# Reordering the head and the third stage of a streaming encoder layer on eight cores

## The edit

The head computes j = 0 and j = 1 on block 0 first (twelve sections), then j = 0 and j = 1 on block 1. Sections 4 to 9 are issued before tiles 4 and 5; tiles 4 to 7 wait for the landing of sections 6, 8, 9 and 10 where they waited for tile 3 and sections 1, 3 and 4. Because j = 1 on block 0 writes over the last rows of `U` and `XB`, those rows are kept in `tail_u` and `tail_x` and put back before block 1. In the third stage the second last tile's second gate half follows the last tile's transpose in both superblocks, the elementwise work of tile 2 is emitted 1.9 later in the program's schedule, chunk scalings scheduled between 64.5 and 66.7 move to 66.7, and the last piece of 256 columns is cut in two of 128.

```diff
-        def chunk_items(chunks, t0, dt_samp, dt_main):
+        def chunk_items(chunks, t0, dt_samp, dt_main, hold):
             items = []
             t = t0
             for n, c in enumerate(chunks):
                 dt = dt_samp if c.per == 8 else dt_main
                 for i in range(c.per):
-                    items.append((t, lambda c=c, i=i: c.scale(i)))
+                    items.append((hold[1] if hold[0] < t < hold[1] else t, lambda c=c, i=i: c.scale(i)))
...
-        def phase1_pieces(k):
+        def phase1_pieces(k, j):
...
-                sl, slr = section(0, 1, 0, sec)
+                sl, slr = section(0, 1, j, sec)
...
+        def keep_tail(j, k):
+            hi = k.rel + 16 + k.N
+            OP('dve', lambda e, d: d(e.tensor_copy(out=tail_u[:, j, 0:2], in_=U[:, hi - 2:hi])), reads=[ures("U", k)], writes=[res(f"tail_u{j}")])
+            OP('pool', lambda e, d: d(e.tensor_copy(out=tail_x[:, j, 0:15], in_=XB[:, hi - 15:hi])), reads=[ures("XB", k)], writes=[res(f"tail_x{j}")])
+
+        def take_tail(j, k):
+            hi = k.rel + 16 + k.N
+            OP('dve', lambda e, d: d(e.tensor_copy(out=U[:, hi - 2:hi], in_=tail_u[:, j, 0:2])), reads=[res(f"tail_u{j}")], writes=[ures("U", k)])
+            OP('pool', lambda e, d: d(e.tensor_copy(out=XB[:, hi - 15:hi], in_=tail_x[:, j, 0:15])), reads=[res(f"tail_x{j}")], writes=[ures("XB", k)])
...
-                t_fx = 10
-                OP('dve', lambda e, d: d(e.tensor_tensor(out=tap(t_fx)[:, 0:16], in0=tap(t_sw)[:, 16:32], in1=invcnt[:, jp, :], op=ALU.mult)),
-                   reads=[tres[t_sw], res("invcnt")], writes=[tres[t_fx]])
-                OP('dve', lambda e, d: d(e.tensor_tensor(out=qT[:, j, 0:16], in0=tap(t_fx)[:, 0:16], in1=XB[:, 16:32], op=ALU.subtract)),
-                   reads=[tres[t_fx], xr], writes=[ares("qT", j, k)])
+                OP('dve', lambda e, d: d(e.tensor_tensor(out=fx[:], in0=tap(t_sw)[:, 16:32], in1=invcnt[:, jp, :], op=ALU.mult)),
+                   reads=[tres[t_sw], res("invcnt")], writes=[res("fx")])
+                OP('dve', lambda e, d: d(e.tensor_tensor(out=qT[:, j, 0:16], in0=fx[:], in1=XB[:, 16:32], op=ALU.subtract)),
+                   reads=[res("fx"), xr], writes=[ares("qT", j, k)])
...
-        def o_items(f, t, lead=4.0):
+        def o_items(f, t, lead=4.0, late=0.0):
             e = t + T_O
-            return [(t - lead, f.load), (t, f.o), (e + 0.1, f.square), (e + 1.5, f.mean), (e + 1.9, f.root), (e + 2.7, f.scale),
-                    (e + 4.1, f.resid), (e + 5.5, f.cast)], e
+            return [(t - lead, f.load), (t, f.o), (e + 0.1 + late, f.square), (e + 1.5 + late, f.mean), (e + 1.9 + late, f.root), (e + 2.7 + late, f.scale),
+                    (e + 4.1 + late, f.resid), (e + 5.5 + late, f.cast)], e
...
-                put(o_items(fs[i + 2], t, 4.0 if i else -0.8))
+                put(o_items(fs[i + 2], t, *((4.0, 0.0) if i else (-0.8, 1.9))))
...
-            if tail:
-                em_items(fs[n - 2], (1,))
-                put(tr_items(fs[n - 1], t))
-                put(half_items(fs[n - 2], 1, t, False))
-            else:
-                put(half_items(fs[n - 2], 1, t, False))
-                put(tr_items(fs[n - 1], t))
-                em_items(fs[n - 2], (1,))
+            em_items(fs[n - 2], (1,))
+            put(tr_items(fs[n - 1], t))
+            put(half_items(fs[n - 2], 1, t, False))
             em_items(fs[n - 1], (0, 1), (0, 1, 2, 3))
             if not tail:
                 put(half_items(fs[n - 1], 0, t, False))
                 put(half_items(fs[n - 1], 1, t, False))
                 return items
-            for c0, w in ((0, 256), (256, 256), (512, 256), (768, 256)):
+            for c0, w in ((0, 256), (256, 256), (512, 256), (768, 128), (896, 128)):
...
-        after = {4: res("land3"), 5: ring_res[0], 6: ring_res[2], 7: ring_res[3]}
+        after = {4: ring_res[5], 5: ring_res[7], 6: ring_res[8], 7: ring_res[9]}
         tiles = [phase0_ops(tl, [after[tl.gi]] if tl.gi in after else []) for tl in sb_info[0].tiles]
         ld, sq, rt, dd, tr, hc = ([t[q] for t in tiles] for q in range(6))
-        p0, p1 = phase1_pieces(k0), phase1_pieces(k1)
+        p0, p1, q0 = phase1_pieces(k0, 0), phase1_pieces(k1, 0), phase1_pieces(k0, 1)
 
         def seq(*fns):
             def run():
@@ -1052,25 +1057,33 @@
             lambda: load_section([res("land0")]), sq[0], rt[0], load_section, dd[0], warm(5), tr[0],
             sq[1], rt[1], load_section, dd[1], hc[0], warm(2), tr[1],
             sq[2], rt[2], dd[2], hc[1], warm(2), tr[2],
-            ld[4], ld[5], sq[3], rt[3], load_section, load_section, load_section, hc[2], dd[3],
-            part(p0, 0, 256, S_XA), tr[3], hc[3], part(p0, 0, 256, S_CA), part(p0, 256, 512, S_XA, S_CA),
-            sq[4], rt[4], dd[4], ld[6], ld[7], part(p0, 0, 512, S_BA))()
+            sq[3], rt[3], *[load_section] * 6, hc[2], dd[3], ld[4], ld[5],
+            part(p0, 0, 256, S_XA), tr[3], hc[3], part(p0, 0, 256, S_CA), part(p0, 256, 512, S_XA, S_CA), part(p0, 0, 512, *secs[2:]))()
         phase1_unit(0, sb_info[0], 0, k0, pre_banks=list(range(6)), between={
-            'xa': seq(sq[5], rt[5], load_section, load_section),
-            'u': seq(dd[5], part(p0, 0, 512, S_ZA), tr[4], part(p0, 0, 512, S_XB), tr[5]),
-            'conv': seq(hc[4], hc[5], part(p0, 0, 512, S_ZB)),
-            'win': seq(sq[6], load_section, load_section, rt[6], part(p1, 512, 768, *secs[:5]))})
-        seq(dd[6], tr[6], hc[6], part(p1, 512, 768, S_ZB), part(p1, 768, 896, *secs[:3]),
-            sq[7], rt[7], load_section, load_section, dd[7], tr[7], hc[7], part(p1, 768, 896, *secs[3:]), part(p1, 896, 1024, *secs))()
+            'xb': seq(*[load_section] * 3, ld[6], part(q0, 0, 512, *secs[:4]))})
+        keep_tail(0, k0)
+        phase1_unit(0, sb_info[0], 1, k0, pre_banks=list(range(6)), between={
+            'xa': seq(sq[4], rt[4]),
+            'u': seq(dd[4], tr[4], part(q0, 0, 512, S_XB), ld[7]),
+            'conv': seq(hc[4], sq[5], rt[5], dd[5], tr[5], part(q0, 0, 512, S_ZB)),
+            'v': hc[5],
+            'xb': seq(sq[6], rt[6], sq[7], rt[7]),
+            'win': seq(part(p1, 512, 768, *secs[:2]), dd[6], tr[6], part(p1, 512, 768, S_BA), dd[7], tr[7], hc[6], hc[7],
+                       part(p1, 512, 768, *secs[3:]), part(p1, 768, 1024, *secs))})
+        keep_tail(1, k0)
+        load_wgrp()
         rot['bank:0,1,2,3,4,5,6,7'] = 6
-        load_wgrp()
+        bank_state['singles'] = list(range(8))
+        for j in (0, 1):
+            take_tail(j, k0)
+            phase1_unit(0, sb_info[0], j, k1, pre_banks=list(range(6)) if j == 0 else None)
         for sbi in range(nsb):
             info = sb_info[sbi]
             bank_state['singles'] = [4, 2, 3, 5, 6, 7, 0, 1] if sbi else list(range(8))
             for j in range(8):
                 for k in info.order:
-                    if (sbi, j, k.idx) != (0, 0, 0):
-                        phase1_unit(sbi, info, j, k, pre_banks=list(range(6)) if (sbi, j, k.idx) == (0, 0, 1) else None)
+                    if sbi > 0 or j > 1:
+                        phase1_unit(sbi, info, j, k)
...
-                items += chunk_items(chunks, 21.0, 1.0, 3.0)
+                items += chunk_items(chunks, 21.0, 1.0, 3.0, (64.5, 66.7))
```

More of the change, by code:

```diff
@@ L159, in build_program @@
         mhalf = sb("mhalf", [128, 1], F32)
+        fx = sb("fx", [128, 16], F32)
         epsc = sb("epsc", [128, 1], F32)
```

## The program it belongs to

```python
h = _rmsnorm(x, g_pre)
xa, ba, ca, za, xb, zb, ga, gb = jnp.split(h @ w_in, cuts, axis=-1)
u = ca * xa                                  # conv over 3 rows, with the two rows before
conv = conv_b + sum(conv_w[k] * up[:, k:k + L] for k in range(3))
ya = ((ba * conv) * jax.nn.silu(za)) @ w_a_out
# xb: trailing mean over 2, 4, 8 or 16 rows by channel group, minus xb itself -> d
mixed = jnp.einsum('blgc,gcd->blgd', d, w_grp).reshape(b, L, D_POOL) * pool_scale
yb = (mixed * jax.nn.silu(zb)) @ w_b_out
m = jax.nn.sigmoid(ga) * ya + jax.nn.sigmoid(gb) * yb
x1 = x + _rmsnorm(m @ w_o, g_post)
out = x1 + (p[i] @ w_ple) * jax.nn.sigmoid(x1 @ w_pgate)
```

## Where the time went without the edit

| what | value |
|---|---|
| median of 3 runs | 771.56 us (771.42 to 773.33) |
| the profiled execution's own time | 770.78 us |
| its span, slowest core | 769.2 us (eight cores: 767.9 to 769.2) |
| PE busy | 756.0 us, 98% of the span |
| DVE, ACT, POOL busy | 340.3, 260.5, 322.4 us |
| granted TensorE clock | 0.999 to 1.0 on all cores |
| chain that ended last | PE 96%, DMA 2%, DVE 1%, ACT 1% |

### Its profile

The page is one execution under the profiler, slowest core; times in us unless marked ns, Lnnn a source line. Parts: engine busy times, 40 slices in busy tenths (PEclk is TensorE's granted clock), DMA queues, the critical chain, the costliest instruction groups (busy, mean ns, idle before and its releaser), DMA issues.

```text
span 769.2 us, 13494 instructions; the slowest of 8 cores (767.9 to 769.2 us)
## 1 busy us (share of the span) xinstructions
PE 756.0 (98%) x4234; PEld 374.5 (49%) x4234; DVE 340.3 (44%) x535; ACT 260.5 (34%) x459; POOL 322.4 (42%) x466
## 2 busy tenths in 40 slices
PE   7999999999999999999999999999999999999997
PEld 3654444444444444444555455554555555554444
DVE  5655454444322112699444545455452212115444
ACT  4432322322233311555433232233331121225554
POOL 4443435556544332355323244554653322213452
PEclk9999999999999999999999999999999999999999
DMA  8996798756998686385255237642475553001532
GB/s 203 178 155 87 107 164 116 94 81 89 198 188 152 100 167 138 98 228 167 83 84 79 32 63 107 83 69 37 61 123 100 81 72 56 1 1 55 161 114 110
DMA packets 37127, 82.41 MB, mean 107 GB/s; under 512 B 4282, under 2 KB 5827, under 8 KB 37060
## 3 DMA queue, kind: packets, MB, share of 16 engines
q0 software_dynamic: 26960, 48.31, 44.3%
q1 hardware_dynamic: 10098, 33.23, 14.0%
q10 hardware_dynamic: 2, 0.00, 0.0%
HBM read 120.57 MB, written 9.27 MB: 169 GB/s over the span
## 4 chain that ended last, share of the span: by engine, by line
PE 96%; DMA 2%; DVE 1%; ACT 1%; issue 0%; POOL 0%; SPq 0%; DVEq 0%; ACTq 0%; POOLq 0%
PE ps L604 43%; PE ps L768 31%; PE ps L824 8%; PE ps L878 7%; PE ps L574 2%; PE ps L727 2%; PE ps L889 2%; DMA ring<-w_in 1%; PE ps L862 1%; DMA arena<-xp 1%; PE ps L929 0%; ACT hb L429 0%; PE ps L447 0%; DVE hT L514 0%; DVE hb L901 0%
## 5 line engine op out<-in xcount | busy, mean ns | idle before, releaser
L604 PE MATMUL ps<-hT,ring 128*128 128x512 bf16 (+1 forms) x1824 | 335.2, 345 | 0.0
L604 PEld LDWEIGHTS ps<-hT,ring 128*128 128x128 bf16 x1824 | 162.1, 98 | 168.7
L768 PE MATMUL ps<-hT,ring 128*128 128x512 bf16 (+1 forms) x640 | 124.2, 347 | 0.0
L319 POOL DMA_DIRECT2D ring<-w_in x128 | 70.0, 547 | 89.7 <-PE ps L604 60.6
L790 DVE TENSOR_TENSOR arena<-ps,arena 128x512 f32<-128x512 f32 (+1 forms) x40 | 24.5, 612 | 149.0 <-PE ps L768 109.0
L798 POOL TENSOR_TENSOR mT<-arena 128x512 bf16<-128x512 f32 (+1 forms) x40 | 44.4, 1110 | 102.8 <-DVE arena L794 102.3
L768 PEld LDWEIGHTS ps<-hT,ring 128*128 128x128 bf16 x640 | 57.6, 98 | 60.3
L683 POOL TENSOR_TENSOR arena<-XB 128x526 f32<-128x526 f32 (+1 forms) x40 | 39.7, 992 | 106.4 <-ACT XB L661 95.0
L906 POOL TENSOR_TENSOR arena<-hb,arena 128x512 f32<-128x512 f32 x30 | 50.9, 1697 | 40.7 <-DVE hb L901 39.4
L780 ACT ACTIVATE arena<-ps 128x512 f32<-128x512 f32 (+1 forms) x40 | 21.3, 533 | 133.8 <-PE ps L768 133.8
L768 PE MATMUL ps<-vT,ring 128*128 128x512 bf16 (+1 forms) x320 | 65.4, 347 | 0.0
(11 more groups left out here) (94 smaller groups left out, 735.0 us busy)
## 6 DMA issues: line engine op xcount, KB each, us to landing
ring<-w_in POOLq DMA_DIRECT2D x128, 256.0 KB, 5.8
arena<-xp SPq DMA_DIRECT2D x32, 512.0 KB, 7.1
yp<-arena SPq DMA_DIRECT2D x15, 512.0 KB, 3.8
ring<-w_a_out POOLq DMA_DIRECT2D x16, 256.0 KB, 6.6
ring<-w_b_out POOLq DMA_DIRECT2D x16, 256.0 KB, 6.2
wo_sb<-w_o POOLq DMA_DIRECT2D x8, 256.0 KB, 7.1
wpg_sb<-w_pgate POOLq DMA_DIRECT2D x8, 256.0 KB, 5.5
U<-xT SPq DMA_DIRECT2D x3, 512.0 KB, 6.8
```

Of the source, the lines that this page charges most:

```text
L319: OP('pool', lambda e, d: d(e.dma_start(out=ring[:, slot, :, :], in_=ring_seq[i])), reads=list(after), writes=[ring_res[slot]], dma=f"ring ...
L604: ins = e.matmul(bank(bi)[:, 0:N], lhsT=sl[:, kk, :], rhs=hT[:, kk, k.rel:k.rel + N], start=(kk == 0), stop=(kk == 7))
L768: ins = e.matmul(bank(bi)[:, 0:N], lhsT=sl[:, kk, :], rhs=act[:, kk, k.rel:k.rel + N], start=(kk == 0), stop=(kk == 7))
```

## Forecast, written ahead of the run

TensorE, busy for 98% of the span, was taken to bound the kernel. 771.56 + 0.2 (head) - 1.2 (third stage) - 0.4 (last pieces) gave about 770.1; with landings perhaps better spread, 769.9 us was predicted, range 767.9 to 772.6.

## On the chip

The kernel needs nearly the same time, 0.42% more.

The changed kernel takes 774.51 us (median of 6 runs, 773.59 to 775.92) beside 771.49 us for the kernel before: ratio 1.0042, 95% interval 1.0027 to 1.0056. It is slower by 0.4%. One of the six executions of the kernel before ran in a slower state (847.87 us) and is not in the ratio.

The account below looks back on a forecast made before the run.

Parts of the forecast that it names:

- the wait for the fourth: Head: TensorE's 1.3 us wait for the fourth weight section should go, as six sections go out ahead of tiles 4 and 5.
- gate matmuls stood behind VectorE's multiply: Third stage: of 1.4 us in which gate matmuls wait on VectorE's multiply, held scalings and new order return 1.2 us.
- some 1.5 us of new wait replaces 1.3 us of old: head about zero: Head: tile 7 lands last, its transpose runs at about 41 us, TensorE is there at 39.5; the fourth section's wait goes.
- Last pieces: Kernel's end: ScalarE's 0.39 us at 256 columns and two VectorE steps behind it shrink at half width, about 0.4 us.
- The forecast's other side: Head: sections 10 to 12 and tiles 4 to 7 hold TensorE in turn, 4 us, about 773 us; slower by over 0.3%: 0.15.

## Afterwards

### Why the prediction was wrong

**Main cause.** The change makes the loads of tiles 4 to 7 wait for the landing of weight sections 6, 8, 9 and 10 (and tile 7 in fact for the buffer of tile 4). On the slowest core of the traced execution tile 4 was requested at 23.60 us and landed 11.31 us later, TensorE waited 4.56 us before its transpose with its clock falling behind it, and the second stage began about 7 us late. With the old requests put back and all else of the change kept, the kernel took 771.68 us in place of 774.51; with the old head and the new third stage 770.54 us. So the head costs 4.0 us: 2.8 by the late requests, and 1.1 by the rest of the new order. By the length of the head in the traces that rest is 2.0 us, 1.5 of waits at two transposes and 0.5 at sections; in the run with the old head the last stores took 0.8 us longer, which hides the difference.

**What held.** The forecast let six sections go ahead of the late tiles and so end the wait for the fourth. That wait did go: TensorE waited 0.9 to 1.5 us for it before, and after the change no core waits for a section before 31 us. And the third stage did return its waits, in which gate matmuls stood behind VectorE's multiply: 1.2 us were forecast, 1.6 us were measured between the start of the second stage and the second superblock, with the old head as with the new. Which of the third stage's edits did it was not separated.

**The step that failed: "some 1.5 us of new wait replaces 1.3 us of old: head about zero".** It let twelve sections and eight tiles land at 37 to 38 us, tile 7 last, and placed one wait, at tile 7. Three things were wrong with it.

First, the order of landing was not weighed, only its end. The end came at 37.5 us on core 1 and at 42.2 us on core 0, but the first late tile is needed long before. Its transpose stands in TensorE's order ahead of sections 11 and 12, and its chain of square, statistics and scaling takes 3.9 us (34.99 to 38.84 us on core 0), so it would have had to land at about 30 us (TensorE was done with section 10 at 34.3 us); it landed at 34.9. Moving the transposes behind those sections did not help (774.62 us): then the sections came late, up to 2.1 us in one wait, because tiles and sections shared the engines. With tile 4 alone requested early the kernel took 773.71 us and the transpose of tile 5 waited up to 4.9 us. Only with all four loads under their old conditions (771.68 us) did the waits break up into pieces of 1.6 us or less, 1.2 to 2.4 us a core at sections and 1.5 us at transposes.

Second, the price of a gap was taken as its length. On core 0 the granted clock was 0.66 of full speed from 38 to 42 us and 0.92 from 42 to 46, after a gap of 4.56 us; a group of eight 512-column matmuls took 3.56 us there, 1.89 us at full speed, so most of it ran at the lower of the two levels, 1.2 GHz in place of 2.4. On core 4, after gaps of 0.45 and 2.06 us, the clock was 0.50 from 38 to 42 us: the lower level throughout, while TensorE was busy for 2.88 of the 4 us (window: length, PE, PEld, DVE, ACT, POOL busy, clock, DMA share, GB/s):

```profile
38.00:42.00 4.00, 2.88 (x13) 1.28 (x12) 2.87 (x4) 3.07 (x7) 0.98 (x2) 0.50 0.28 113
```

An estimate from the granted clocks of the 4 us windows: from 30 to 50 us the lower clock took 1.7 us of full-speed time from core 0 (4 x 0.34 + 4 x 0.08) and 3.4 us from core 4 (0.88, 0.50 and 0.77 from 34 to 46 us), about as much as the 3.6 us that core 4 waited there. With the four loads under their old conditions every core kept 1.00 from 30 to 50 us. The Trainium skill, page "TensorE: Matmul & The Clock Gate", section "Part 1: The HAM clock gate", says that the gate on the array's clock has two states, 1.2 and 2.4 GHz, and is set by how busy TensorE has been recently; the granted clock of core 4, 1.00 from 30 to 34 us and 0.50 from 38 to 42, agrees.

Third, one number was given for eight cores. The second stage began 1.2 us late on one core and 6.9 us late on another in the same execution, and the time is that of the slowest. Before, the cores' second stages began within 1.2 us of each other. Summing the reads of one core hides this. Transfer speed is part of it at most: from 18 to 26 us core 1, which lost least, moved 193 and 182 GB/s and core 0 164 and 157, at full DMA share on both, but cores 4 to 7 moved only 137 to 156 and lost 3.1 to 4.6 us, less than core 0. Which core is the slowest changed from execution to execution. Why the cores differ stays open.

**What else the order costs.** With no loads of tiles 4 to 7 at all (769.41 us) TensorE still waited 0.46 and 1.04 us on every core for the scaled tiles 5 and 7. In the new order ScalarE and VectorE do this work between the second unit's own: on core 0 the squares of tiles 6 and 7 follow each other at 43.49 and 44.94 us, behind a copy of that unit. This part of the loss, 1.5 us, is not the transfers'. The forecast had put one wait of 1.5 us at tile 7, from the landing of that tile. That the size agrees is luck: 1.04 us are at tile 7 and 0.46 at tile 5, they stay when nothing has to land, and beside them stood the larger wait for the landing of the first late tile.

**Last pieces: 0.4 us forecast, none measured.** The forecast let the work on the last pieces shrink at half width. From the first of the last pieces to the end it is 7.7 to 7.8 us after and 7.5 to 8.2 before. The halved pieces add two VectorE instructions, and on core 0 the last of them ends 5.7 us after the first piece's start instead of 5.4; the span ends 2.0 us behind it instead of 2.6, behind a smaller store.

**The forecast's other side** named the mechanism, tiles and sections holding TensorE in turn, with 4 us of waits and 773 us. It lacked the clock and the slowest core. The windows that the sum read, with 0.82 and 1.05 of the DMA engines busy, spoke for it.

### What to carry to other kernels

When transfers are full, moving one load ahead moves another behind: find for each load the latest landing that its first user in the fixed order allows, with the elementwise chain between, and check the first late one, not the last. A condition that delays a load until another has landed is only as harmless as the time that this leaves, and the slowest core decides that. A long wait of TensorE can cost more than its length, since the clock may fall behind it.

### What the runs showed of the hardware

A load of 512 KB took 11.31 us beside the cast loads of weight sections, and as little as 3.5 us on the same core with the queue nearly empty. The Trainium skill, page "DMA: Bandwidth & Descriptors", section "Issuing engines are not separate DMA queues", says that transfers of all issuing engines run on the same 16 DMA engines and interleave; that the tile's load, issued by SyncE, took three times as long beside sections issued by GpSimd is in line with it.

The length of a single gap did not decide whether the clock fell: core 3 of the changed kernel waited 0.94, 2.21 and 1.60 us between 32 and 42 us and stayed at 1.00; core 4 waited 0.45 and 2.06 us between 31 and 36 us and fell to 0.50.

The issue of a 128 KB or 64 KB store at the end, 0.33 us as a rule, took up to 2.17 us on the SyncE queue in the kernel with the old head and the new third stage, and 0.33 us on all cores in the changed kernel, with the same code at that place. In the first a transfer of instructions started just before the longest issue on every core, in the second none fell among these stores; that this is the cause is not shown. On the two cores with the longest issues, 1.96 and 2.17 us, the end took longest (9.2 and 9.4 us from the first of the last pieces, beside 7.9 to 8.6), and in the median the ends gave back half of the third stage's gain.
